# Gate projections of the retention branch, tile by tile inside its first pass

### What does this kernel compute?

```python
D_MODEL, SEQ, RET_HEADS, RET_QK_DIM, RET_V_DIM, RET_CHUNK = 1024, 2048, 4, 64, 128, 128

z = h @ w_in
qa, ka, va, qr, kr, vr, ret_gate, merge_a, merge_r = jnp.split(z, split_idx, axis=-1)
...
def retention_chunkwise(q, k, v, log_gamma):       # called forwards, and on flipped inputs
    ...
    kv = jnp.einsum('bhnjd,bhnje->nbhde', kc * zeta[None, :, None, :, None], vc)
    def step(state, kv_n):
        return state * chunk_decay + kv_n, state
    _, r_prev = lax.scan(step, jnp.zeros((b, nh, dk, dv), jnp.float32), kv)
    cross = jnp.einsum('bhncd,nbhde->bhnce', qc * xi[None, :, None, :, None], r_prev)
    return (intra + cross).reshape(b, nh, s, dv)
...
y = rmsnorm(y, ret_norm).reshape(b, s, RET_V_W) * jax.nn.silu(ret_gate)
p_r = y @ w_branch_r
```

### What was edited?

The run of the two gate loads goes from both engines' streams, and its 32 tiles are taken inside the first pass: two ahead of its slots, and two in each slot, one before and one after the slot's products. ScalarE takes a slot's two Silus ahead of its state copies. GpSimd's load of the merge's first weights, which waits for the last gate tile, goes behind the first two chunks of its work for the second pass.

```diff
+    GATE_TILES = [(('rg', i), tt) for i in range(2) for tt in range(NT)]
+
+    def pe_gate(pe, i):
+        load, tt = GATE_TILES[i]
+        pe_tokens(pe, load, (tt,))
+
+    def act_gate(act, i):
+        load, tt = GATE_TILES[i]
+        if i == 0:
+
+            act.wait_ge(ZQK.sem, ZQK.at(RET_UNITS[-1]))
+        act.wait_ge(VMM.sem, VMM.at((load, tt)))
+        act.activation(out=SG[:, tt, load[1] * 256:(load[1] + 1) * 256], in_=ps(6 + tt % 2, 0, 256),
+                       func=AF.Silu).then_inc(GCA.sem, GCA.up((load, tt)))
+
-    def pe_tokens(pe, load):
+    def pe_tokens(pe, load, tiles=range(NT)):
         sl = SLOT[load]
-        pe.wait_ge(WSL[sl].sem, WSL[sl].at(load))
-        for tt in range(NT):
+        for tt in tiles:
+            if tt == 0:
+                pe.wait_ge(WSL[sl].sem, WSL[sl].at(load))
...
     def pe_rt(pe):
         pe_rt_kt(pe, 0)
+        pe_gate(pe, 0)
+        pe_gate(pe, 1)
         for sl in range(NSL):
             if sl + 1 < NSL:
                 pe_rt_kt(pe, sl + 1)
+            pe_gate(pe, 2 * sl + 2)
             pe_rt_kv(pe, sl)
+            pe_gate(pe, 2 * sl + 3)
...
-        pool_merge(pool, 0)
         pool.wait_ge(RSA.sem, RSA.at('xi'))
         pool.wait_ge(ZQK.sem, ZQK.at(RET_UNITS[-1]))
         for n in range(NT):
+            if n == 2:
+                pool_merge(pool, 0)
...
     def act_rt(act):
+        act_gate(act, 0)
+        act_gate(act, 1)
         for sl in range(NSL):
+            act_gate(act, 2 * sl + 2)
+            act_gate(act, 2 * sl + 3)
             act_rt_state(act, sl)
...
-            for load in LOADS[10:]:
+            for load in LOADS[10:12]:
                 pe_tokens(pe, load)
...
-            for load in LOADS[10:]:
+            for load in LOADS[10:12]:
                 act_tokens(act, load)
```

More of the change, by code:

```diff
@@ L985, in act_tokens @@
     def act_tokens(act, load):
[L986 to L994, removed]
         for tt in range(0, NT, 2):
```

### What does the profiler show before the change?

How to read it: one execution, slowest core, us unless ns; L and a number is a source line. 1 busy time by engine, 2 the same in 40 slices (tenths; PEclk the granted TensorE clock), 3 DMA queues, 4 the chain that set the end, 5 groups by cost and what they waited for, 6 DMA issues and landing times.

```text
span 1884.0 us, 27280 instructions; the slowest of 8 cores (1880.0 to 1884.0 us)
## 1 busy us (share of the span) xinstructions
PE 1694.8 (90%) x9796; PEld 853.6 (45%) x9796; DVE 753.2 (40%) x1204; ACT 690.7 (37%) x1044; POOL 223.1 (12%) x300
## 2 busy tenths in 40 slices
PE   0699999999985799798998976999969999999999
PEld 0344444444431365445553764444423444444444
DVE  3544344343363523463346357433453222222111
ACT  1422112221434489856993245222124221121100
POOL 0000110001104200031003117000000010100100
PEclk9999999999998799999998977999988999999999
DMA  9877858778250100003001212322122362834623
GB/s 254 218 146 148 170 120 177 146 145 157 38 103 1 23 13 2 1 1 63 2 2 18 34 18 37 60 34 34 23 45 45 68 105 48 165 74 86 110 64 88
DMA packets 53587, 145.30 MB, mean 77 GB/s; under 512 B 11856, under 2 KB 14672, under 8 KB 53456
## 3 DMA queue, kind: packets, MB, share of 16 engines
q0 software_dynamic: 32960, 83.96, 28.7%
q1 hardware_dynamic: 19344, 55.40, 9.1%
q10 hardware_dynamic: 1152, 4.19, 0.9%
HBM read 214.90 MB, written 8.39 MB: 119 GB/s over the span
## 4 chain that ended last, share of the span: by engine, by line
PE 75%; ACT 8%; DVE 5%; issue 4%; POOL 3%; SPq 3%; DMA 1%; ACTq 0%; DVEq 0%; POOLq 0%
PE pp L540 16%; PE pp L544 16%; PE pp L567 15%; ACT arena L1079 5%; PE pp L981 5%; PE pp L1042 4%; PE pp L1398 3%; PE pp L1402 3%; PE pp L1417 3%; PE pp L1025 2%; PE pp L824 2%; SPq L276 2%; PE pp L1390 2%; PE pp L1394 2%; POOL arena L1288 1%
## 5 line engine op out<-in xcount | busy, mean ns | idle before, releaser
L540 PE MATMUL pp<-arena 128*128 128x512 bf16 x1408 | 339.5, 382 | 12.5 <-ACT arena L477 9.4
L544 PE MATMUL pp<-arena 128*128 128x512 bf16 x1408 | 335.9, 382 | 0.0
L567 PE MATMUL pp<-arena 128*128 128x512 bf16 x1408 | 305.4, 379 | 0.0
L643 DVE TENSOR_TENSOR arena<-arena,pp 128x512 bf16<-128x512 f32 x176 | 120.8, 687 | 409.9 <-PE pp L544 399.0
L596 ACT ACTIVATE arena<-pp 128x512 f32<-128x512 f32 x176 | 104.8, 597 | 463.3 <-PE pp L540 463.3
L1079 ACT ACTIVATE arena<-pp 128x1024 bf16<-128x1024 f32 x256 | 239.1, 1044 | 11.9 <-PE pp L1025 11.6
L540 PEld LDWEIGHTS pp<-arena 128*128 128x128 bf16 x1408 | 137.9, 98 | 186.6 <-issue 25.7
L544 PEld LDWEIGHTS pp<-arena 128*128 128x128 bf16 x1408 | 138.5, 98 | 167.9 <-issue 3.9
L567 PEld LDWEIGHTS pp<-arena 128*128 128x128 bf16 x1408 | 137.7, 98 | 167.7 <-issue 3.4
L1042 PE MATMUL pp<-arena 128*128 128x129 bf16 x2048 | 164.5, 221 | 9.3 <-ACT arena L1079 6.9
L1042 PEld LDWEIGHTS pp<-arena 128*128 128x128 bf16 x2048 | 116.9, 98 | 71.5 <-issue 69.3
(11 more groups left out here) (148 smaller groups left out, 1595.9 us busy)
## 6 DMA issues: line engine op xcount, KB each, us to landing
arena<-w_ada SPq DMA_DIRECT2D x72, 512.0 KB, 9.5
arena<-f1w POOLq DMA_DIRECT2D x44, 512.0 KB, 11.3
arena<-f2w POOLq DMA_DIRECT2D x44, 512.0 KB, 7.7
outT<-arena SPq DMA_DIRECT2D x16, 512.0 KB, 4.6
arena<-f1w POOLq DMA_DIRECT2D x16, 384.0 KB, 14.0
arena<-f2w POOLq DMA_DIRECT2D x16, 384.0 KB, 11.2
arena<-f1w POOLq DMA_DIRECT2D x16, 320.0 KB, 16.9
arena<-w_in POOLq DMA_DIRECT2D x10, 512.0 KB, 5.9
```

What stands on the lines that cost most here:

```text
L540: mm = pe.matmul(ps(2 * q), lhsT=W1s[sl][:, k, fl * 128:(fl + 1) * 128], rhs=HTG[:, k, half * 512:(half + 1) * 512], start=(k == 0), stop= ...
L544: mm = pe.matmul(ps(2 * q + 1), lhsT=W3s[sl][:, k, fl * 128:(fl + 1) * 128], rhs=HTG[:, k, half * 512:(half + 1) * 512], start=(k == 0), s ...
L567: mm = pe.matmul(ps(4 + half), lhsT=W2s[j % 2][:, f, dl * 128:(dl + 1) * 128], rhs=GT[:, f, half * 512:(half + 1) * 512], start=(f == 0), ...
L643: dve.tensor_tensor(out=GT[:, f, half * 512:(half + 1) * 512], in0=SL[q], in1=ps(2 * q + 1), op=ALU.mult).then_inc(GLU.sem, GLU.up((n, tg, ...
```

### How long did it take before?

| | |
|---|---|
| time, median of 3 runs | 1885.6 us (1883.72 to 2140.65) |
| profiled execution, its own time | 1885.62 us |
| span of its slowest core, core 4 | 1884.0 us (cores: 1880.0 to 1884.0 us) |
| TensorE busy | 1694.8 us, 90% of the span |
| VectorE, ScalarE, GpSimd busy | 753.2 us (40%), 690.7 us (37%), 223.1 us (12%) |
| chain that ended last | TensorE 75%, ScalarE 8%, VectorE 5%, issue 4% |
| gate matmuls and those of the values (L981) in that chain | 5% |

### What was predicted before the run?

The prediction took TensorE to bound the new pass: 32 x 0.877 + 0.33 + 15 x 0.68 = 38.6 us in place of 52.2, a gain of 13.6 us. It forecast 1872 us, range 1867 to 1878.

### What happened to the run time?

The edit saved 0.82% of the run time.

The kernel after takes 1869.93 us, the one before 1885.3 us in the same comparison: a ratio of 0.9918 with a 95% interval of 0.9898 to 0.9937, so 15.4 us less.

The account below looks back on a forecast made before the run.

Parts of the forecast that it names:

- the pass belongs to VectorE and the gate run to TensorE: Before the change: VectorE busy 23.00 of 23.85 us in the first pass, TensorE 27.28 of 28.35 us in the gate run.
- a slot would become 2.43 us of TensorE: First pass: 0.68 + 1.75 us of TensorE per slot, above VectorE's 1.53 us and ScalarE's 1.47 us.
- The sum: Gate matmuls and first pass: 38.6 us in place of 52.2, a gain of 13.6 us.
- The old stretch: Gate run and first pass, one behind the other before the change: 52.2 us.
- The new pass: First pass with gate tiles inside, bound by TensorE: 32 x 0.877 + 0.33 + 15 x 0.68 = 38.6 us.
- the clock of the pass: First pass: TensorE, kept busy, should stay at 1.00, where the granted clock was 0.57.
- The rival: First pass, ScalarE: table loads of 1.283 us make slots 4.0 us, time near 1894 us; slower by over 2%: chance 0.02.
- the covered scan: End of the first pass: a last gate tile over the last scan gives back about 1 us more.
- the moved weight loads: Second pass: the merge's weight loads, issued by GpSimd inside it, may take away the 1 us given back.

### Why was the prediction right?

The forecast was 1872 us in a range of 1867 to 1878, and 1869.93 us was measured.

**The main cause.** The forecast said that the pass belongs to VectorE and the gate run to TensorE, and that putting one into the other lets both work at once. That is what happened: gate matmuls and first pass together went from 53.2 to 39.1 us, 14.1 of the 15.4 us gained. That the room was real, and cost nothing, was shown directly: with 13.1 us of useless matmuls added to the old pass the kernel took 1884.21 us, a ratio of 0.9999 (0.9989 to 1.0009) to the kernel without them, and the pass 24.10 in place of 23.85 us, with VectorE busy for 22.93.

**The new bound.** The forecast said that a slot would become 2.43 us of TensorE, with VectorE and ScalarE beneath it. It is 2.42 us, with no wait of TensorE inside; VectorE is busy 26.55 and ScalarE 22.61 of the stretch's 39.1 us. It did not say what this means for the second tile of a slot. A slot of the old pass was about 1.63 us, of which TensorE needs 0.68 at its full clock, so there was room for one tile of 0.88 us. In these lines of the old pass (core 4; start us, us, instructions, and in brackets the wait ahead of them) a slot lasts from 1105.65 to 1107.29. Its products (L1177) take 0.35 us to the start of the next work at the high clock (1102.64 to 1102.99) and 0.57 us at the low one (1105.65 to 1106.22); the transposes ahead of the former took 0.33 us.

```profile
1102.64 0.41 PE L1177 MATMUL pp<-arena 128*64 128x128 bf16 x8
1102.99 0.40 PE L1163 MATMUL pp<-arena 128*128 128x128 bf16 x4
...
1105.65 0.64 PE L1177 MATMUL pp<-arena 128*64 128x128 bf16 x8 [0.45 <-DVE arena L1188]
1106.22 0.61 PE L1163 MATMUL pp<-arena 128*128 128x128 bf16 x4
1107.29 0.64 PE L1177 MATMUL pp<-arena 128*64 128x128 bf16 x8 [0.45 <-DVE arena L1188]
```

With only 16 of the 32 tiles inside the pass, one in each slot, the kernel took 1870.2 us (ratio 0.9922, 0.9899 to 0.9946): gate matmuls and pass gained 13.3 of the 14.1 us. The second tile lengthens its slot by 0.88 us (from 1.54 to 2.42) and takes as much from the run: it pays little there, and serves to cover VectorE's last scan. With one tile in each slot TensorE waits 1.59 us for that scan, with two 0.32 us.

**The sizes.** The sum was 52.2 - 38.6 = 13.6 us; measured were 53.2 - 39.1 = 14.1. The old stretch was put 1.0 us too short: it was read from 1072.0 us on, but the first gate matmuls start at 1071.0, and the table load at 1072.1 already waits for them. The new pass was put too short by about half a microsecond: TensorE is busy for 38.29 us, and no term of the sum held the 0.8 us in which the third gate tile waits for the first Silu, behind the load of its table. The two errors partly cancel.

**The clock.** The forecast let the clock of the pass rise from 0.57 to 1.00 and counted the pass's matmuls at the high level, 2.4 GHz. It did rise. The Trainium skill ("TensorE: Matmul & The Clock Gate", "What's actually happening") says that the low level, 1.2 GHz, is the state of an engine with little to do and that activity releases it; the trace agrees, with 0.57 where TensorE waited in every slot and 1.00 where the gate matmuls fill them. The rise is a part of the gain: told from TensorE's side, some 7.8 of the 14.1 us are waits that are gone (8.6 us before, 0.8 after), and 6.2 us are the same matmuls, which keep it busy for 38.29 in place of 44.49 us. By itself it brings nothing: with the useless matmuls in the old pass the clock rose to 1.00 as well, and the time stayed, because VectorE paced the slots. It makes room for the tiles: at the low level TensorE had 0.45 us of waiting in a slot, half of what a tile takes. No run had the gate tiles in the pass at the low level.

**The way it could have gone slower.** The rival was a table load at every change between Silu and state copy, 1.283 us each. There is one load in the whole pass. The Trainium skill ("ScalarE: Activation LUTs", "Table sets: the hidden batching unit") says that cheap functions such as copy are in every table set; the trace agrees, with 32 Silus and 30 copies in turn behind a single load of 1283 ns.

**The neighbours.** The forecast gave the second pass about 1 us back for the covered scan, and let the moved weight loads take it away. The pass went from 45.6 to 44.8 us. The waits behind this moved more than the sum: those that VectorE's masked scores end fell from 4.2 to 1.5 us, those that GpSimd ends rose from 6.4 to 9.9 us, one of 2.1 us among them behind the loads' issue. With the load left at its old place, ahead of GpSimd's products, the second pass took 49.4 us and the kernel 1872.93 us; so the place of this load is worth some 3 to 4 us, more than the forecast had given it.

The merge was 1.1 us shorter, which no term held. Its first 14.2 us show a higher granted clock (core 4, before and then after: stretch and length, busy us of PE, PEld, DVE, ACT and POOL, the granted clock, DMA share, GB/s):

```profile
1169.80:1184.00 14.20, 14.20 (x53) 5.84 (x54) 2.67 (x4) 3.92 (x5) 1.73 (x4) 0.80 0.93 150
1149.30:1163.50 14.20, 14.19 (x58) 6.08 (x59) 3.62 (x6) 3.92 (x5) 1.74 (x4) 0.87 0.93 152
```

From 0.80 to 0.87 is worth 14.2 x 0.07 = 1.0 us, and behind it the clock is 1.00 in both. The same head had 0.91 on this core with the useless matmuls in the old pass, and that merge took 166.8 us in place of 168.6 (168.2 on core 2). So this part of the gain was luck: it depends on when the clock rises in the merge, and what sets that was not looked into.

### What carries over to other kernels?

When two pieces of work stand one behind the other and different engines bound them, read for the one with the waiting engine how much that engine could do in a slot at full pace: slot time less its own work. That much is free, and here it was one tile; what is put in beyond it only moves the work and gains little more than a covered tail. And look at what waited for the end of the moved work: whatever an in-order engine does behind such a wait (here the issue of four loads ahead of the next pass's products) is carried along to the new place.

### What did the runs show of the hardware that was not expected?

TensorE took 120 additional 128x256 matmuls, 13.1 us of work, into a pass of 23.85 us at the cost of 0.25 us. With them its granted clock went from 0.57 to 1.00, and the transposes and products that had been at the low level in most slots all ran at the high one. The room came from both: its waits for VectorE fell from 7.6 to 0.2 us, and the pass's own work from 16.21 us busy to about 10.6 (23.66 less 13.1). Where the clock is low while TensorE waits, its spare time can thus be more than its idle time shows.
